# Up and pooled-gate blocks of a hybrid decoder layer as seven block products instead of eight

## The chip, the cores and the metric

The kernel runs on one core of a Trainium2 chip. The metric is device time in microseconds (us), the median of several executions. All rows below come from one profiled execution of the kernel before.

## The reference

One layer of a decoder is run for 512 prompt tokens and 8 samples of 4 tokens (544 tokens in all, `NT`), in float32. What matters here is the first half of the layer, where everything is fed by one projection of `u`:

```
u = x * (1 + scale(c)) + shift(c)
z, xbc, dt, q, k, v, ig, fg, og, up, gl = split(u @ w_in)
A: y_ssd  = rms_norm(ssd_scan(silu(conv(xbc)), dt) * silu(z))
B: y_m    = head_norm(mlstm_scan(q, k, v, ig, fg)) * sigmoid(og)
C: y_pool = (mean over trailing windows 2/4/8/16 of up, minus up) @ pool_w * pool_scale
merged = g0 * (y_ssd @ w_br_ssd) + g1 * (y_m @ w_br_mlstm) + g2 * (y_pool @ w_br_pool),  g = sigmoid(gl)
x = layer_norm(ALPHA * x + (1 + gate) * (merged @ w_out))
```

Then follows a mixture of experts, which the change does not touch. The states of scan, convolution and pooling are outputs too.

## The kernel before

Activations lie feature by token: `uT` is 128 partitions x 8 tiles x 544 tokens. Weights come in blocks of 256 output columns (1 MB each) through a ring of four slots (`ring`, loaded by SP when the block four places earlier is done). `ORDER` is the list of blocks as TensorE takes them.

There are two ways to multiply a block. The dense one (`dense_part`) takes 8 tiles of the inner dimension x 2 halves of the columns x 2 halves of the tokens: 32 matmuls, which the profile shows as 64 records. The other one (`fast_part`) cuts weights and activations into 2 x 2 corners and makes seven products of 4 matmuls (8 records each, 56 in all) named P1, p6, P2, p7, p5, Q4, p3. It needs sums of the activations' corners (`F5, F6, F7, F3`, made once by VectorE, counted in `forms_ready`), sums of the weights' corners (`sum_weights`: four additions on GpSimd for each block, counted in `weight_sums`), and five additions on VectorE after the products (`fast_second`, `fast_part3`, `fast_c22`, `fast_c21`, `fast_c12`, counted in `sums_out`) and two evacuations on ScalarE (`fast_keep`, `fast_c11`). In the order P1 p6 P2 p7 p5 Q4 p3 the product p7 goes into the bank of p6, so it waits for `fast_second`; P2 waits for `fast_keep`.

Before the change the blocks of z, xbc, q, k, v, og, two of the three gates and one branch go the fast way. The four `up` blocks and the four `gate2` blocks go the dense way.

The stage that the change is about is the scan of branch A. It has eight steps (`STEPS`: four chunks of 128 tokens x two groups). In each step TensorE transposes inputs (`ssd_in`), waits for weights that VectorE and ScalarE have made from them, and multiplies (`ssd_mid`, `ssd_back`); between these pieces stand blocks of other work (`fill`): in steps 0 to 3 the `up` blocks, in step 4 the first gate block, in step 5 the pooled branch's own small matrix (`pool_linear`, eight pieces), in step 6 the first block of its output projection, in step 7 the second gate block. Meanwhile GpSimd makes the window means of two `up` tiles at a time (`pooled(g)`, g = 0 to 3; each ends by raising `pool_d`); pieces 6 and 7 of `pool_linear` wait for `pool_d` = 4. GpSimd takes its instructions in the order in which they are written.

Ahead of the scan GpSimd stores the convolution's state (`conv_p`, `conv_s`); all plain stores count in one semaphore, `stored`, by 16 each.

Three places outside of the scan are touched too. In the input stage ScalarE evacuates the first xbc block's corner (`fast_c11("xbc", 0)`) behind five exponentials of gate rows (`row_exponentials`) and the SiLU of z (`z_rest(1)`); the next block's P1 waits for that corner. Near the end of the mixers, `row_pieces(n)` on VectorE takes pieces of the conditioning rows out of two alternating banks, and TensorE's next spread (`ada_spread`) waits for the bank. And the squares for the norm of branch A (`SQ`) and the sums of `u` for q, k, v have places of their own.

## Time and profile before

| what | value |
|---|---|
| time, median of 3 | 1346.94 us (1345.51 to 1347.34) |
| the profiled execution, its own time | 1347.89 us |
| its span, first to last instruction | 1345.7 us |
| TensorE (PE) busy | 1256.1 us, 93% |
| VectorE (DVE) busy | 637.3 us, 47% |
| ScalarE (ACT) busy | 247.4 us, 18% |
| GpSimd (POOL) busy | 347.1 us, 26% |
| mean granted clock of TensorE | 0.984 |

The shares are over the whole span and its stages have different limits; busy matmuls overlap a little, so the start of one group to the start of the next is its cost. A row of the time line reads: start in us, length in us, engine, line, operation, output and inputs with shapes, count; in brackets the idle time of the engine just before it and what ended it. The profiled time is 2.2 us above its span and 0.95 us above the median.

### The profile page before, as it was taken

What the parts mean: (1) busy time and instruction counts of PE and PEld (TensorE: products, weight loads), DVE (VectorE), ACT (ScalarE), POOL (GpSimd) and SP (SyncE); (2) the same over time, 40 slices, a digit from 0 to 9 for tenths busy, and PEclk for the clock granted to TensorE, in tenths of its full rate; (3) what the DMA queues carried; (4) which work ended last, traced back from release to release, by engine and by line L of the source; (5) the groups of instructions that cost most, each with busy time, mean ns of one, the idle gap of its engine ahead of it and who ended that gap; (6) DMA issues with size and microseconds to landing.
All of it is one profiled execution on the core that took longest, in us unless ns stands there. A gap on an engine that the chain in (4) does not pass through costs nothing.

```text
span 1345.7 us, 15197 instructions
## 1 busy us (share of the span) xinstructions
PE 1256.1 (93%) x5860; PEld 911.0 (68%) x5860; DVE 637.3 (47%) x1158; ACT 247.4 (18%) x399; POOL 347.1 (26%) x350
## 2 busy tenths in 40 slices
PE   5989999999999999999999999998999989999954
PEld 2667888877877888888887777766668644444421
DVE  0768565555447132236566566563464581111117
ACT  1221221121111010012222222320100111111114
POOL 0434325980002243431111044441200010000020
PEclk9989999999999999999999999999999999999987
DMA  9711332122524212223122355548660546999933
GB/s 389 281 69 65 102 93 86 59 96 66 190 91 157 94 63 94 92 107 85 45 87 50 136 172 188 189 150 319 249 255 33 207 172 222 342 340 356 326 127 124
DMA packets 46615, 214.26 MB, mean 159 GB/s; under 512 B 5457, under 2 KB 19121, under 8 KB 32329
## 3 DMA queue, kind: packets, MB, share of 16 engines
q1 hardware_dynamic: 32720, 158.18, 32.8%
q0 software_dynamic: 13824, 55.13, 11.6%
q8 instruction: 46, 0.75, 0.2%
q14 instruction: 25, 0.20, 0.0%
HBM read 181.60 MB, written 32.05 MB: 159 GB/s over the span
## 4 chain that ended last, share of the span: by engine, by line
PE 76%; DVE 11%; DMA 9%; ACT 2%; issue 1%; POOL 0%; SPq 0%; DVEq 0%; ACTq 0%; POOLq 0%
PE PS L819 30%; PE PS L759 17%; PE PS L1339 5%; PE PS L1240 4%; DMA proj<-in_wexp 3%; PE PS L1357 3%; DMA ring<-in_wstream 2%; DMA ring<-in_wexp 2%; DMA G<-in_rowv 1%; PE PS L1184 1%; PE PS L923 1%; PE PS L954 1%; PE PS L837 1%; DVE proj L1907 1%; PE PS L1114 1%
## 5 line engine op out<-in xcount | busy, mean ns | idle before, releaser
L819 PE MATMUL PS<-uT,ring 128*128 128x272 f32 x736 | 185.7, 397 | 2.9 <-ACT merged L1426 2.9
L819 PEld LDWEIGHTS PS<-uT,ring 128*128 128x128 f32 x736 | 139.4, 191 | 34.2 <-issue 6.2
L759 PE MATMUL PS<-proj,ring 128*128 128x272 f32 x512 | 121.5, 393 | 1.6 <-ACT proj L1529 1.6
L759 PE MATMUL PS<-uT,ring 128*128 128x272 f32 x512 | 120.7, 393 | 0.0
L759 PEld LDWEIGHTS PS<-uT,ring 128*128 128x128 f32 x512 | 96.4, 190 | 23.9 <-issue 5.2
L759 PEld LDWEIGHTS PS<-proj,ring 128*128 128x128 f32 x512 | 96.3, 190 | 22.9 <-ACT proj L1529 2.1
L551 POOL TENSOR_TENSOR shared<-ring 128x512 f32<-128x512 f32 x16 | 20.4, 1275 | 225.2 <-PE PS L819 175.8
L819 PE MATMUL PS<-proj,ring 128*128 128x272 f32 x288 | 73.6, 401 | 3.2 <-DVE proj L1798 1.6
L1339 PE MATMUL PS<-proj,work 128*128 128x512 f32 x160 | 71.9, 603 | 4.2 <-DMA proj<-in_wexp 4.2
L551 POOL TENSOR_TENSOR work<-ring 128x512 f32<-128x512 f32 x22 | 29.5, 1341 | 168.5 <-PE PS L819 168.4
L819 PEld LDWEIGHTS PS<-proj,ring 128*128 128x128 f32 x288 | 55.1, 193 | 17.3 <-issue 6.0
L551 POOL TENSOR_TENSOR work<-work,ring 128x512 f32<-128x512 f32 x44 | 60.7, 1380 | 1.9 <-POOL ring L551 0.2
L2478 DVE TENSOR_TENSOR work<-work,PS 128x256 f32<-128x256 f32 x16 | 6.7, 422 | 112.5 <-ACT work L1701 111.4
L1240 PE MATMUL PS<-ring,merged 128*128 128x256 f32 x256 | 57.3, 381 | 0.0
L1339 PEld LDWEIGHTS PS<-proj,work 128*128 128x128 f32 x160 | 30.1, 194 | 39.5 <-issue 36.0
L707 POOL DMA_INDIRECT work<-u_rows,ridx x16 | 15.8, 989 | 150.6 <-PE PS L1330 125.1
L1240 PEld LDWEIGHTS PS<-ring,merged 128*128 128x128 f32 x256 | 47.9, 190 | 7.5 <-issue 1.3
L551 POOL TENSOR_TENSOR ring<-ring 128x512 f32<-128x512 f32 x38 | 51.6, 1357 | 0.0
L819 PE MATMUL PS<-G,shared 128*128 128x272 f32 x192 | 50.2, 401 | 0.0
L819 PE MATMUL PS<-work 128*128 128x272 f32 x192 | 47.9, 392 | 0.0
L551 POOL TENSOR_TENSOR shared<-shared,ring 128x512 f32<-128x512 f32 x32 | 44.1, 1378 | 1.3
L819 PE MATMUL PS<-uT,work 128*128 128x272 f32 x176 | 43.9, 392 | 0.0
(512 smaller groups left out, 2037.3 us busy)
## 6 DMA issues: line engine op xcount, KB each, us to landing
ring<-in_wstream SPq DMA_DIRECT2D x79, 1024.0 KB, 5.0
proj<-in_wexp SPq DMA_DIRECT2D x10, 3072.0 KB, 13.3
ring<-in_wexp SPq DMA_DIRECT2D x6, 3072.0 KB, 12.7
expert_rows<-proj SPq DMA_DIRECT2D x16, 512.0 KB, 13.2
proj<-in_caug POOLq DMA_DIRECT2D x10, 514.0 KB, 6.0
out_cm_s<-proj POOLq DMA_DIRECT2D x10, 514.0 KB, 6.9
proj<-in_wstream SPq DMA_DIRECT2D x4, 1024.0 KB, 9.6
expert_rows<-proj POOLq DMA_DIRECT2D x1, 4096.0 KB, 14.3
```

The source lines that it names most:

```text
L551: g_.tensor_tensor(dst, x, y, ALU.add).then_inc(weight_sums, 1)
L707: pool.indirect_dma_start(X3[b % NBUF], None, u2rows, bass.IndirectOffsetOnAxis(ap=ridx[:, b:b + 1], axis=0)).then_inc(x_got[b % NBUF], 16)
L759: last = mm(acc(mi)[:, h, :], wblk(b % RING, kt, mi), rhs[:, kt, h * HALF:(h + 1) * HALF], start=kt == 0, stop=kt == KT - 1)
L819: last = mm(PS[:, bank, 0:HALF], w[:, q, :], t[:, q, :], start=new and q == 0, stop=q == 3, skip_group_check=True)
L837: last = mm(PS[32 * j:32 * j + 32, ada_bank(n), 0:256], cTs[:, kt, :], (ahead(b) if b < RING else ring[:, b % RING, :])[:, kt * 256:(kt + ...
L923: last = mm(PS[:, 4, (h - 8 * g) * 64:(h - 8 * g + 1) * 64], Es[:, h * P:(h + 1) * P], xdt[:, h * 64:(h + 1) * 64], start=True, stop=True)
L954: last = mm(acc(n % 2)[:, h, :], ring[:, b0 % RING, (g * 2 + k) * 256 + m * P:(g * 2 + k) * 256 + m * P + P], upt[:, 2 * g + k, h * HALF:( ...
L1114: last = mm(PS[:, 4 + j, 0:257], qs[:, (2 * h + k) * P:(2 * h + k + 1) * P], CT[:, h, k, :], start=False, stop=k == 1)
L1184: mm(PS[:, 5 + m % 3, 0:257], km[32 * r:32 * r + 32, jh, k * P:(k + 1) * P], vs[32 * r:32 * r + 32, :], start=True, stop=True, tile_positi ...
L1240: last = mm(PS[:, 2 * (c % 2) + i // 2, i % 2 * 256:i % 2 * 256 + 256], merged[:, kt, t0:t0 + P], ring[:, b % RING, kt * 256:(kt + 1) * 25 ...
L1339: last = mm(PS[:, 2, :], XT3[b % NBUF][:, kt, :], E3[b % NBUF][:, kt * 512:(kt + 1) * 512], start=kt == 0, stop=kt == KT - 1)
L1357: last = mm(PS[:, 4 + n, :], HT3[b % NBUF][:, f * P:(f + 1) * P], E3[b % NBUF][:, 4096 + f * 1024 + n * 512:4096 + f * 1024 + (n + 1) * 51 ...
```

## The change

The `up` and `gate2` blocks join the fast list as `MID_BLOCKS`, in the order of the scan steps, between the input blocks and q, k, v. For that

- the sums of `u` move: F7 is from the start on written over the corner of `uT` that nothing else reads after the gate rows' matmul (so `make_forms` waits for `gates_psum`), and F5, F6, F3 are copied into `G` once the stores from `G` are done (three copies on VectorE behind a wait for `stored` = 80, ahead of the scan). All later blocks use these; the sums of `u` for q, k, v and their copies are gone.
- GpSimd makes the weights' sums for the eight blocks: those of `up` 0 and 1 ahead of the scan, and one block's ahead of each of the first three `pooled(g)`. Odd `up` blocks have a second set of places (`odd_sums`), so that the sums of a block can be made while the one before is in use.
- VectorE makes the five additions of each block inside the scan's steps. ScalarE's copies of whole halves (`up_half`, `gate_half`) become `fast_keep`, `fast_c11` and, for gates, `scan_sigmoids`.
- the squares lie in the work buffer; `fast_c11("xbc", 0)` stands ahead of `row_exponentials`; each block's third `row_pieces` stands at the end of the block before.

```diff
+MID_BLOCKS = [("up", i) for i in range(4)] + [("gate2", i) for i in range(4)]
+FAST_BLOCKS = IN_BLOCKS + MID_BLOCKS + QKV_BLOCKS + SCAN_BLOCKS + BR1_BLOCKS
...
 def sum_weights(name, i):        # GpSimd
+                before_ = FAST_BLOCKS[n - 2] if name == "up" and i > 1 else FAST_BLOCKS[n - 1]
                 pool.wait_ge(w_loaded[b % RING], 16 * (b // RING))
+                if name == "up" and i < 2:
+                    before_ = IN_BLOCKS[-1]
+                    pool.wait_ge(group_done, after(*before_, "p3"))
                 if n:
-                    pool.wait_ge(group_done, after(*FAST_BLOCKS[n - 1], "p5"))
+                    pool.wait_ge(group_done, after(*before_, "p5"))
...
             pool.wait_ge(stored, n_stored[0])
+            pool.wait_ge(rows_copied, 48)
+            pool.wait_ge(tok_ready, 4)
+            sum_weights("up", 0)
+            sum_weights("up", 1)
...
             def pooled(g):
-                pool.wait_ge(up_copied, 2 * g + 2)
+                pool.wait_ge(c11_out, FAST["up", g] + 1)
+                pool.wait_ge(sums_out, SUMS * (FAST["up", g] + 1))
...
             for g in range(4):
+                if g < 3:
+                    sum_weights(*MID_BLOCKS[g + 2])
                 pooled(g)
+            sum_weights("gate2", 1)
...
 def fill(s, part):               # TensorE, inside the scan
-                if part == 0:
+                if name != "br2":
+                    fast_part(name, i, rhs, *((0, 8), (8, 12), (12, FAST_UNITS))[part])
+                elif part == 0:
                     dense_half(name, i, rhs, 0)
...
             fast_keep("xbc", 0)   # ScalarE
+            fast_c11("xbc", 0)
             row_exponentials()
             z_rest(1)
-            fast_c11("xbc", 0)
...
             fast_third("z", 3)    # VectorE
+            dve.wait_ge(stored, 80)
+            dve.wait_ge(rows_copied, 48)
+            for k in (0, 1, 3):
+                do(v.tensor_copy(scan_forms[k], in_forms[k]), forms_ready)
...
             for s in range(NS):
+                x = MID_BLOCKS[s] if s < 5 else MID_BLOCKS[5] if s == 7 else None
                 ssd_inputs(s)
                 ssd_exponents(s)
+                if 1 <= s <= 5:
+                    fast_c12(*MID_BLOCKS[s - 1])
                 if s == 7:
                     merge_half(2, 1)
+                if x:
+                    fast_second(*x)
                 ssd_weights(s)
+                if x:
+                    fast_part3(*x)
                 ssd_results(s)
+                if x:
+                    fast_c22(*x)
                 ssd_finish(s)
+                if x:
+                    fast_c21(*x)
...
             for i in range(4):    # VectorE, last branch
                 if i:
-                    row_pieces(N_ADA_FIRST + 3 * i - 2)
                     row_pieces(N_ADA_FIRST + 3 * i - 1)
...
                     row_pieces(N_ADA_FIRST)
+                if i < 3:
+                    row_pieces(N_ADA_FIRST + 3 * i + 1)
```

The order on two engines, as it stands in the built programs. First GpSimd, from the two stores of the convolution's state to the first `pooled`, before; L528 is a store, L602 and L603 begin `pooled(0)`, and `stored` in the brackets is the count of landed stores.

```order
L528 DMA out_conv_p<-merged 1536x1x3 [waits conv_tail]
L528 DMA out_conv_s<-merged 1536x1x32
L528 DMA out_pool_p<-proj 128x2x15 [waits phist_loaded,conv_silu,up_copied,conv_pre,stored]
L528 DMA out_pool_s<-proj 128x2x32
L602 MEMSET merged 128x2x15
L603 COPY merged<-proj 128x2x512 [waits pool_step]
```

The same place in the change; L554 is an addition of `sum_weights`, in three sets of four, for `up` 0, 1 and 2.

```order
L531 DMA out_conv_p<-merged 1536x1x3 [waits conv_tail]
L531 DMA out_conv_s<-merged 1536x1x32
L554 TENSOR_TENSOR shared<-ring 128x512 [waits w_loaded2,group_done,tok_ready,rows_copied,stored]
L554 TENSOR_TENSOR shared<-shared,ring 128x512 [waits weight_sums]
L554 TENSOR_TENSOR ring<-ring 128x4x128
L554 TENSOR_TENSOR shared<-shared,ring 128x512 [waits group_done,weight_sums]
...
L554 TENSOR_TENSOR shared<-ring 128x512 [waits w_loaded0,phist_loaded,group_done,conv_silu,conv_pre]
...
L531 DMA out_pool_p<-proj 128x2x15 [waits sums_out,c11_out]
L531 DMA out_pool_s<-proj 128x2x32
L614 MEMSET merged 128x2x15
```

Twelve additions now stand between the conv stores and `pooled(0)`, the first of them behind `stored`, and four more ahead of each of `pooled(1)` and `pooled(2)`. Next VectorE, from the last block of the input stage (z block 3) to the first inputs of the scan (L1979), before.

```order
L1790 TENSOR_TENSOR proj<-PS,proj 128x272 [waits group_done,conv_pre]
L1798 TENSOR_TENSOR proj<-PS,proj 128x272 [waits group_done,sums_out]
L1954 COPY xsC<-proj 128x64 [waits tok_ready,conv_silu,sums_out]
L1955 COPY xs<-proj 128x1280 [waits dve_step]
L1807 TENSOR_TENSOR proj<-PS,proj 128x272 [waits group_done,xs_ready]
L1812 TENSOR_TENSOR proj<-PS,proj 128x272 [waits group_done,sums_out]
L1979 TENSOR_TENSOR work<-PS,tg 128x512 [waits ssd_xb,z_silu,sums_out]
```

And in the change, where the scan's first inputs are L1996.

```order
L1803 TENSOR_TENSOR proj<-PS,proj 128x272 [waits group_done,conv_pre]
L1811 TENSOR_TENSOR proj<-PS,proj 128x272 [waits group_done,sums_out]
L1962 COPY G<-proj 128x1088 [waits rows_copied,stored,sums_out]
L1962 COPY G<-proj 128x1088 [waits forms_ready] x2
L1971 COPY xsC<-proj 128x64 [waits tok_ready,conv_silu,forms_ready]
L1972 COPY xs<-proj 128x1280 [waits dve_step]
L1820 TENSOR_TENSOR proj<-PS,proj 128x272 [waits group_done,xs_ready]
L1825 TENSOR_TENSOR proj<-PS,proj 128x272 [waits group_done,sums_out]
L1996 TENSOR_TENSOR work<-PS,tg 128x512 [waits ssd_xb,z_silu,sums_out]
```

Three copies behind the wait for `stored` now stand ahead of the two copies, of the last two sums of z block 3 and of the scan's inputs. On ScalarE, from the first xbc block's kept corner (L1420 before, L1445 in the change) to the exponentials of the rows, before.

```order
L1420 COPY merged<-PS 128x272 [waits sums_out,group_done]
L1463 ACT_TABLE_LOAD
L1463 ACTIVATE G<-G 16x544 [waits row_dve]
L1464 ACTIVATE G<-G 16x544 [waits act_step]
L1465 ACTIVATE G<-G 4x544 [waits act_step]
```

And in the change.

```order
L1445 COPY merged<-PS 128x272 [waits sums_out,group_done]
L1451 ACTIVATE merged<-PS 128x272 [waits sums_out,group_done]
L1488 ACT_TABLE_LOAD
L1488 ACTIVATE G<-G 16x544 [waits row_dve]
L1489 ACTIVATE G<-G 16x544 [waits act_step]
```

The corner's evacuation (L1451) has moved ahead of the load of the exponential's table and of the five exponentials.

## Rows read from the trace of the kernel before

**Rows 1.** The page, busy time by engine, share of the span and instructions.

```profile
PE 1256.1 (93%) x5860; PEld 911.0 (68%) x5860; DVE 637.3 (47%) x1158; ACT 247.4 (18%) x399; POOL 347.1 (26%) x350
```

**Rows 2.** Time line of PE: `ssd_mid(0)`, and two products of a fast block.

```profile
200.50 2.00 PE L923 MATMUL PS<-work 128*128 128x64 f32 x16 [0.77 <-DVE work L1996]
...
439.13 2.00 PE L819 MATMUL PS<-uT,ring 128*128 128x272 f32 x8
440.97 2.00 PE L819 MATMUL PS<-work 128*128 128x272 f32 x8
```

**Rows 3.** Time line of POOL: first instruction of each `pooled`, last of the first and fourth.

```profile
213.26 0.74 POOL L528 DMA_DIRECT2D out_pool_p<-proj  x1 [32.72 <-ACT proj L1522]
...
227.92 0.91 POOL L627 TENSOR_TENSOR proj<-merged,proj 128x32 f32<-128x32 f32 x2
231.48 0.82 POOL L528 DMA_DIRECT2D out_pool_p<-proj  x1 [2.65 <-ACT proj L1522]
...
251.21 0.79 POOL L528 DMA_DIRECT2D out_pool_p<-proj  x1 [0.61 <-POOL proj L627]
...
275.43 0.79 POOL L528 DMA_DIRECT2D out_pool_p<-proj  x1 [0.61 <-POOL proj L627]
...
300.12 0.59 POOL L627 TENSOR_TENSOR proj<-merged,proj 128x32 f32<-128x32 f32 x2
```

**Rows 4.** Time line of PE, step 5: pieces 6 and 7 of `pool_linear`.

```profile
308.11 3.90 PE L954 MATMUL PS<-proj,ring 128*128 128x272 f32 x16 [1.24 <-ACTq L1532]
```

**Rows 5.** Time line of PE, input stage: first P1 of xbc 1, then p3 of xbc 2.

```profile
94.74 3.96 PE L819 MATMUL PS<-uT,ring 128*128 128x272 f32 x8 [2.93 <-ACT merged L1426]
...
123.01 2.07 PE L819 MATMUL PS<-proj,ring 128*128 128x272 f32 x8 [1.19 <-DVE merged L1798]
```

**Rows 6.** Time line of DVE, input stage: third sum of xbc 0, first of xbc 1.

```profile
88.67 0.44 DVE L1790 TENSOR_TENSOR merged<-PS,merged 128x272 f32<-128x272 f32 x1
...
101.70 0.44 DVE L1783 TENSOR_TENSOR proj<-PS,proj 128x272 f32<-128x272 f32 x1 [7.76 <-PE PS L819]
```

**Rows 7.** Time line of ACT, input stage: row exponentials, and the table load behind them.

```profile
88.62 0.66 ACT L1463 ACTIVATE G<-G 16x544 f32<-16x544 f32 x1 [6.72 <-DVEq L1878]
...
92.04 1.28 ACT L1455 ACT_TABLE_LOAD   x1
```

**Rows 8.** Busy time in two stretches, then PEclk, DMA share and GB/s.

```profile
94.00:100.80 6.80, 6.06 (x14) 4.58 (x15) 0.00 (x0) 0.98 (x3) 0.00 (x0) 0.50 0.28 119
930.20:933.60 3.40, 3.40 (x8) 2.56 (x9) 0.00 (x0) 0.00 (x0) 2.53 (x4) 0.51 0.63 229
```

**Rows 9.** Time line of POOL: the store of the convolution's sample state is issued.

```profile
179.45 1.08 POOL L528 DMA_DIRECT2D out_conv_s<-merged  x1
```

**Rows 10.** DMA issues, 175 to 200 us: KB each, median us from issue to landing.

```profile
out_conv_s<-merged POOLq DMA_DIRECT2D x1, 192.0 KB, 14.3
```

**Rows 11.** Source view of DVE's copies of sums of `u`: ns min/median/max.

```profile
L2120 DVE COPY G<-work x2: 726/726/726, 517.8 to 530.6; 128x1088 f32<-128x1088 f32 x2
```

**Rows 12.** Time line of DVE: step 0's first input, step 1's last exponent.

```profile
192.96 0.69 DVE L1979 TENSOR_TENSOR work<-PS,tg 128x512 f32<-128x512 f32 x1 [0.78 <-ACT proj L1458]
...
212.92 0.69 DVE L1990 TENSOR_SCALAR work<-work 128x1024 f32<-128x1024 f32 x1
```

**Rows 13.** Source view of `sum_weights`: ns min/median/max, one of its five forms.

```profile
L551 POOL TENSOR_TENSOR work<-work,ring x44: 1259/1273/2310, 47.6 to 579.8; 128x512 f32<-128x512 f32 x44
```

**Rows 14.** Time line of DVE: F5 and F7 of `u`, POOL idle, then POOL adding.

```profile
44.42 1.29 DVE L1772 TENSOR_TENSOR proj<-uT 128x1088 f32<-128x1088 f32 x1
...
48.71 2.24 DVE L1774 TENSOR_TENSOR proj<-uT 128x1088 f32<-128x1088 f32 x1
```

**Rows 15.** Time line, last branch: a conditioning copy, a row piece.

```profile
926.07 0.37 ACT L1434 COPY G<-PS 128x256 f32<-128x256 f32 x1 [3.60 <-PE PS L837]
...
928.39 0.41 DVE L2313 SCALAR_TENSOR_TENSOR gs<-PS,gs 32x256 f32<-32x256 f32 x1
```

**Rows 16.** Time line of PE, last branch: the spread that waits.

```profile
928.95 0.67 PE L848 MATMUL PS<-G,C 128*128 128x256 f32 x2 [2.98 <-DVE gs L2313]
```

More of the change, by code:

```diff
@@ L226, in program @@
         no_rows = proj[:, 28:30, :].rearrange("p a t -> p (a t)")[:, 0:D]
-        SQ = [G[:, i, :] for i in (0, 1, 4, 6)]
+        SQ = [work[:, a:a + NT] for a in (0, 2048, 7168, 7712)]
+        inv_sd = work[:, 1028:1028 + NT]
         cpad = merged[:].rearrange("p a t -> p (a t)")
@@ L258, in program @@
         late_sums = [shared[:, a:a + 512].rearrange("p (q n) -> p q n", q=4) for a in (0, 512, 1024)]
+        odd_sums = [t.rearrange("p (q n) -> p q n", q=4) for t in (work[:, 7168:7680], work[:, 7680:8192], G[:, 2, 0:512])]
         br1_out = work[:, 0:2 * NT].rearrange("p (m t) -> p m t", m=2)
@@ L323, in forms_of @@
         def forms_of(name, i):
-            if (name, i) in SCAN_BLOCKS:
-                return scan_forms
-            return {"qkvo": qkv_forms, "br1": br1_forms}.get(name, in_forms)
+            return {"z": in_forms, "xbc": in_forms, "br1": br1_forms}.get(name, scan_forms)
         def sums_of(name, i):
-            return late_sums if (name, i) in SCAN_BLOCKS + BR1_BLOCKS else in_sums
+            if (name, i) in IN_BLOCKS:
+                return in_sums
+            return odd_sums if name == "up" and i % 2 else late_sums
         def out_tile(name, i, m):
@@ L565, in sum_weights @@
                 if n:
-                    pool.wait_ge(group_done, after(*FAST_BLOCKS[n - 1], "Q4"))
+                    pool.wait_ge(group_done, after(*before_, "Q4"))
                 add(XT4, XT2, quarter(b, 1, 0))
@@ L639, in _ @@
             store(ssd_p, sT)
+            sum_weights("gate2", 2)
             for n in range(4):
+                if n == 2:
+                    sum_weights("gate2", 3)
                 pool.wait_ge(ssd_updone, n + 1)
@@ L778, in fast_part @@
                 wide = order is SERIES_WIDE
-                formed = {"z": 0, "xbc": 0, "br1": 11}.get(name, 8 if (name, i) in SCAN_BLOCKS else 4)
+                formed = {"z": 0, "xbc": 0, "br1": 7}.get(name, 4)
                 for u in range(first, last_):
@@ L1507, in _, with scan_sigmoids @@
             z_rest(3)
-            def gate_half(b, i):
-                n = 8 * MERGES.index(b) + i
-                act.wait_ge(group_done, done(f"gate{b}", i // 2, i % 2))
-                if n >= 2:
-                    act.wait_ge(gate_used, n - 1)
-                nc.scalar.activation(halves(gs[:, i % 2, :]), acc(i % 2), ACT.Sigmoid,
-                                     bias=vv("gate_b", 8 * b + i)).then_inc(gate_ready, 1)
-                act.wait_ge(gate_ready, n + 1)
-                act.sem_inc(acc_free[i % 2], 1)
-            def up_half(i):
-                act.wait_ge(group_done, done("up", i // 2, i % 2))
-                nc.scalar.copy(halves(upt[:, i, :]), acc(i % 2)).then_inc(up_copied, 1)
-                act.wait_ge(up_copied, i + 1)
-                act.sem_inc(acc_free[i % 2], 1)
+            def scan_sigmoids(name, i):
+                n = FAST[name, i]
+                act.wait_ge(c11_out, n + 1)
+                act.wait_ge(sums_out, SUMS * (n + 1))
+                for m in range(2):
+                    t = out_tile(name, i, m)
+                    if name == "qkvo":
+                        nc.scalar.activation(t, t, ACT.Sigmoid).then_inc(og_ready, 1)
+                    else:
+                        nc.scalar.activation(t, t, ACT.Sigmoid, bias=vv("gate_b", 8 * int(name[-1]) + 2 * i + m)).then_inc(gate_ready, 1)
             def pool_half(i):
@@ L2092, in _ @@
                     merge_half(2, 3 + n)
-            F5, F6, F7, F3 = qkv_forms
-            do(v.tensor_tensor(F5, corner(uT, 0, 1), corner(uT, 1, 1), ALU.subtract), forms_ready)
-            do(v.tensor_tensor(F6, corner(uT, 0, 0), F5, ALU.subtract), forms_ready)
-            do(v.tensor_tensor(F3, corner(uT, 1, 0), F6, ALU.subtract), forms_ready)
+            fast_c22("gate2", 3)
+            fast_last("gate2", 3)
             for i in range(1, KT):
@@ L2099, in _ @@
                 do(v.tensor_tensor(SQ[0], SQ[0], SQ[1 + (i - 1) % 3], ALU.add), sq_added)
-            dve.wait_ge(group_done, done("gate2", 3, 1))
-            do(v.tensor_tensor(F7, corner(uT, 0, 1), corner(uT, 0, 0), ALU.subtract), forms_ready)
             merge_half(2, 6)
```

95 lines of the change are left out of this document (49 added, 46 removed).

## Prediction

> **What bounds the kernel now.** I read the page first: TensorE is busy for 93% of the span [rows 1], so what counts is how many products it makes and where it waits. Then its waits in order of time, with the neighbours' time lines beside each. A product of a fast block starts 1.84 us after the one before it (439.13 to 440.97, [rows 2]); I use 1.83, the mean of several in a row. A dense block is eight such pieces, a fast one seven, so each of the eight blocks can give back 1.83 us, 14.7 us in all. Whether it does depends on who sets the pace in the scan, and there three things have to be read together: when GpSimd is done with its four `pooled` [rows 3], when TensorE asks for the last of them [rows 4], and when the first step gets its weights [rows 2].
>
> GpSimd's four `pooled` run almost back to back from 213.26 to 300.71 (300.12 + 0.59). By the starts they take 15.6 (to 227.92 + 0.91), 19.7, 24.2 and 25.3 us. TensorE comes to pieces 6 and 7, which need the fourth, at 308.11 [rows 4], and what it waits for there is ScalarE. GpSimd thus has 7.4 us to spare, no more.
>
> I sum against the profiled execution (1347.89 us, 0.95 above the median) and take that 0.95 off at the end.
>
> **Input stage: -4.7.** TensorE waits 2.93 us at 94.74 for the corner of xbc block 0 [rows 5]. ScalarE could have evacuated it at 89.2, when the third sum is done (88.67 + 0.44) [rows 6], but first makes five exponentials, 88.62 to 92.04, and z's SiLU [rows 7]. From 94.0 to 100.8 the clock is granted at 0.50, its lower level of 1.2 GHz [rows 8]: another 3.4 us. Moved ahead, the corner is done at 89.6 and P1 need not wait. But TensorE cannot keep all of it: at 123.01 it waits again, for VectorE [rows 5], whose chain of convolution taps runs without a gap from 101.70 [rows 6] to there. That chain's start waits for the corner that ScalarE keeps of xbc block 1. In the new order: corner to 89.6, table 1.28 [rows 7], exponentials 3.42 to 94.3, table 1.28 and two SiLUs of about 1.0 together, keep 0.4: 97.0. So the chain starts 4.7 us earlier. VectorE's F7 now waits for the gate rows' matmul; some of that goes into a wait of VectorE that stands right behind, and I charge 0.6, an estimate. GpSimd's additions fall on less of the shorter chain, for which I give back 0.6. Bounds: -7.5 (2.93 + 3.4 + 1.19) and -2.5 (the chain slowed by 1.6 us more). This carries through to the scan, whose times below are counted as if it had not happened.
>
> **The start of step 0: late by 9.0, and half clock, 1.7.** VectorE's three copies wait for `stored` = 80, that is for the landing of the conv store, issued at 179.45 [rows 9] and landed 14.3 us later [rows 10], at 193.75. Before, nothing that TensorE needed waited for it. Behind the copies stand, in VectorE's queue, two more copies, the last two sums of z block 3 (for whose SiLU the scan's inputs wait) and those inputs. Three copies of 0.73 [rows 11] make 2.2; the two others, of 64 and 1280 columns, 1.1 by the same rate; the sums 0.95 (0.44 each [rows 6]); ScalarE's SiLU 0.7 (the wait of 0.78 in rows 12): inputs from 198.7 instead of 192.96 [rows 12]. From there to `ssd_mid(0)` it was 7.54 us (200.50 [rows 2]); now 6.26, since the table of the exponential (1.28) no longer waits for the exponents. That is 205.0 with GpSimd quiet. It is not: its eight additions for `up` 0 and 1 start at the same landing and take 10.2 us by their median of 1.27 [rows 13]. VectorE's subtraction of 128x1088 takes 1.29 alone and 2.24 beside such additions [rows 14], 0.95 more. Eight operations of VectorE between the landing and the weights read SBUF alone; if each pays that, 7.6 us. I take 4.5, as the additions end before the last of them. So `ssd_mid(0)` starts at 209.5 (bounds 205.0 and 212.6), 9.0 late. TensorE does the first four products of `up` 0 within that time, with waits; after such a wait of 2.93 us it got the lower clock [rows 5, 8], so I add one stretch of 3.4 us at half clock, 1.7 us (0 to 3.4).
>
> By the Trainium skill, page "SBUF — State Buffer", section "SBUF: two separate sides", VectorE and GpSimd take a shared pair of ports as an exclusive lock, and the second blocks for the whole instruction of the first. Rows 14 show 0.95 of 1.27 us, so most of that. By the page each of the eight operations would lose up to 1.27 us, 10.2 together, and the sum below would be 5.7 higher; I go by the rows.
>
> **GpSimd's chain: +14.8 at piece 6, with the above.** `pooled(0)` now waits for the last sum of `up` 0, which VectorE makes behind step 1's exponents. Before, these ended 13.1 us after `ssd_mid(0)` began (212.92 + 0.69 [rows 12] less 200.50); with two more sums of 0.47 ahead of `pooled(0)`, 14.1. So it starts at 209.5 + 1.7 + 14.1 = 225.3. Then 15.6, the additions for `up` 3 (5.1), 19.7, a wait, the additions for gate block 0 (5.1), 24.2, 25.3. The wait: those last additions need the fifth product of `up` 3, which TensorE reaches 56.6 us after `ssd_mid(0)` (its own pieces at the durations of before, 1.83 shorter per block), plus 0.5 for late weights: 268.3, where GpSimd is ready at 265.7: 2.6. Sum 97.6: the fourth `pooled` ends at 322.9. TensorE by itself would be there at about 309. Pieces 6 and 7 begin 14.8 later than at 308.11, and what the four `up` blocks and gate block 0 saved, 9.2 us, has gone into that wait of some 13 us.
>
> The 0.5 is an estimate for the steps: on VectorE's way from `ssd_back` to the next weights stands one more sum of 0.44 (two others lie under ScalarE's exponential), and TensorE's time between them is one piece, 1.83, shorter. Before, TensorE waited for such weights in step 0 alone, 0.77 us [rows 2]; I take 0 to 3 for the bounds.
>
> **The wait itself: +1.7**, one stretch of 3.4 us at half clock behind it, as in rows 8 (0 to 3.4).
>
> **Gate blocks 1 to 3: -4.5.** 3 x 1.83 = 5.5. In block 3 the fourth product waits for a sum that stands behind four decays of VectorE, for 1.0 (0 to 1.6). GpSimd's sums for them lie in time that it idles now.
>
> **Last branch: -4.1.** At 928.95 TensorE waits 2.98 us for the row piece that ends at 928.80 [rows 15, 16], behind four merges. Moved ahead of them it ends by 924.7; TensorE then needs only ScalarE's copy, done at 926.44 [rows 15], and goes on at 926.55: -2.4. The 3.4 us at half clock behind the wait [rows 8] go too: -1.7 (or 0).
>
> Squares and the sums for q, k, v cost and give nothing: TensorE does not wait there.
>
> **Sum:** -4.7 + 14.8 + 1.7 - 4.5 - 4.1 = +3.2, 1351.1; in the median's terms 1350.1, say 1350.
>
> **The rivals.**
> *The store is not late (faster).* Data may land sooner than the count of 16 says. If the copies go at 188.5, the inputs start at 193.0, and `ssd_mid(0)` at 199.3 + 3.8 (four of eight operations beside GpSimd) = 203.1. Then `pooled` ends at 314.8, +6.7 at piece 6, and the sum is -4.7 + 6.7 + 1.7 - 4.5 - 4.1 = -4.9: 1342. It decides if `ssd_mid(0)` starts before 205.3. For it: GpSimd waits for the same count before, unseen. Against: the row has a landing, not a guess. 0.20.
>
> *Ports cost more (slower).* All eight operations pay, +3.1; the lower clock lasts 6.8 us as in rows 8, +1.7; and the additions within the chain take 6.6 instead of 5.1, +3.0 for two: 1358. For it: additions of up to 2.31 us [rows 13]. Against: most are at 1.27. It decides once `ssd_mid(0)` lies beyond 211. The port rule of the Trainium skill cited above points this way. 0.20.
>
> *Nothing in sum.* The change does less than it says in the scan, but the input stage keeps 6.5 and the fourth `pooled`, alone during the wait, is 1.5 faster: 1347. 0.18.
>
> The first forecast has 0.42, and a range of its own of 1346 to 1354.
>
> **How the numbers follow.** 0.2% (2.7 us) is about what a measurement of this kernel can tell from no change: slower means over 1349.6, faster under 1344.2. Of the main case 0.27 lies above, 0.15 within. With the rivals: slower 0.27 + 0.20 + 0.02 = 0.49; same 0.15 + 0.13 = 0.28; faster 0.20 + 0.03 = 0.23. The range 1341 to 1359 reaches from the first rival to the second.
>
> **What would show it.** In the new profile: VectorE idle from about 187 to the landing ahead of three copies; `ssd_mid(0)` some 18 us behind the last product of z block 3; TensorE waiting ten microseconds or more for GpSimd ahead of pieces 6 and 7; no wait of 2.9 us and no half clock at xbc block 1; no 2.98 us in the last branch. The prediction is wrong if TensorE meets pieces 6 and 7 without waiting for GpSimd: then the blocks' saving of 9.2 us is kept, and the kernel is faster.

## The result and the profile after

The changed kernel takes 1358.7 us (median of 5, 1356.94 to 1361.27) against 1347.34 us for the kernel before: a ratio of 1.0078 (95% interval 1.0059 to 1.0098), so slower by some 11 us. The profiled execution took 1360.95 us with a span of 1359.2, 13.4 longer than the span before (1359.15 less 1345.72). The page's busy times, to be held against [rows 1]:

```profile
PE 1250.8 (92%) x5796; PEld 902.0 (66%) x5796; DVE 671.4 (49%) x1194; ACT 245.7 (18%) x405; POOL 392.7 (29%) x382
```

TensorE makes 64 records fewer and is busy for 5.3 us less, but the span is longer all the same: it waits more. To see where, I set the start of the same instruction in both traces side by side. What the difference gains or loses between two lines happened between them.

| place (first instruction) | before | after | later by |
|---|---|---|---|
| end of the input stage (row transposes) | 137.85 | 136.38 | -1.5 |
| `ssd_mid(0)` | 200.50 | 209.23 | +8.7 |
| pieces 6 and 7 of `pool_linear` | 308.11 | 325.49 | +17.4 |
| last inputs of step 7 | 329.02 | 348.16 | +19.1 |
| sample update 0, behind gate block 2 | 390.15 | 405.63 | +15.5 |
| norm's mean, behind gate block 3 | 464.80 | 482.35 | +17.6 |
| samples of the second scan, head 0 | 770.55 | 790.05 | +19.5 |
| output projection, behind the last branch | 987.12 | 1002.33 | +15.2 |
| first product behind the last gather | 1308.91 | 1322.63 | +13.7 |

TensorE's time line at the places of [rows 2, 4, 5] and at the waits around them:

```profile
90.92 2.07 PE L837 MATMUL PS<-proj,ring 128*128 128x272 f32 x8 [1.88 <-DVE merged L1811]
...
119.86 3.04 PE L837 MATMUL PS<-proj,ring 128*128 128x272 f32 x8 [3.04 <-DVE merged L1811]
...
195.60 3.66 PE L837 MATMUL PS<-G,shared 128*128 128x272 f32 x8 [2.83 <-POOL shared L554]
202.53 3.79 PE L837 MATMUL PS<-uT,ring 128*128 128x272 f32 x8 [3.27 <-ACT proj L1445]
...
209.23 1.94 PE L941 MATMUL PS<-work 128*128 128x64 f32 x16
...
242.72 2.07 PE L837 MATMUL PS<-uT,ring 128*128 128x272 f32 x8 [1.74 <-DVE proj L1796]
...
301.49 3.74 PE L977 MATMUL PS<-proj,ring 128*128 128x272 f32 x8 [4.77 <-DVE gs L1825]
...
325.49 5.67 PE L977 MATMUL PS<-proj,ring 128*128 128x272 f32 x16 [6.89 <-POOLq L640]
...
433.34 2.07 PE L837 MATMUL PS<-uT,ring 128*128 128x272 f32 x8 [3.68 <-DVE gs L1796]
```

The wait for the corner of xbc 0 at 94.74 [rows 5] is gone, but the one for VectorE's chain has grown from 1.19 to 3.04, and a wait of 0.39 ahead of it (at 89.73 before) to 1.88. Pieces 6 and 7 wait 6.89 for `pool_d` (line 640 is GpSimd's). GpSimd's time line, for [rows 3]:

```profile
223.80 0.75 POOL L531 DMA_DIRECT2D out_pool_p<-proj  x1 [4.15 <-DVE proj L1796]
...
239.04 2.03 POOL L554 TENSOR_TENSOR work<-ring 128x512 f32<-128x512 f32 x1 [0.24 <-POOL proj L639]
...
246.13 0.81 POOL L531 DMA_DIRECT2D out_pool_p<-proj  x1
...
270.79 1.30 POOL L554 TENSOR_TENSOR shared<-ring 128x512 f32<-128x512 f32 x1 [5.37 <-PE PS L837]
...
276.32 0.79 POOL L531 DMA_DIRECT2D out_pool_p<-proj  x1
...
299.58 0.79 POOL L531 DMA_DIRECT2D out_pool_p<-proj  x1 [0.67 <-POOL proj L639]
...
323.54 1.84 POOL L639 TENSOR_TENSOR proj<-merged,proj 128x32 f32<-128x32 f32 x2
```

The first `pooled` starts at 223.80, the fourth ends at 325.38: 101.6 us, with the additions for `up` 3 (239.04 to 246.13) and, behind a wait of 5.37, those for gate block 0 inside. VectorE's time line at the start of the tap chain ([rows 6]), at the landing ([rows 10, 11]), in step 2, and in the decays of the samples' state:

```profile
98.15 0.44 DVE L1796 TENSOR_TENSOR proj<-PS,proj 128x272 f32<-128x272 f32 x1 [1.01 <-ACT proj L1445]
...
191.96 5.25 DVE L1962 COPY G<-proj 128x1088 f32<-128x1088 f32 x3 [6.56 <-DMA out_conv_s<-merged]
197.23 1.14 DVE L1971 COPY xsC<-proj 128x64 f32<-128x64 f32 x1
198.41 1.85 DVE L1972 COPY xs<-proj 128x1280 f32<-128x1280 f32 x1
...
242.81 2.24 DVE L2013 TENSOR_TENSOR work<-work 128x1024 f32<-128x1024 f32 x1 [0.24 <-ACT work L1572]
...
419.26 6.81 DVE L2105 TENSOR_TENSOR proj<-proj,exl 128x512 f32<-128x512 f32 x4
...
429.86 2.87 DVE L2105 TENSOR_TENSOR proj<-proj,exl 128x512 f32<-128x512 f32 x4
432.76 0.44 DVE L1796 TENSOR_TENSOR gs<-PS,gs 128x272 f32<-128x272 f32 x1
```

The copies wait for the conv store, as forecast. But the three copies take 5.25 instead of the 2.2 forecast, and the same four decays 6.81 at 419.26, where GpSimd adds weights, and 2.87 at 429.86, where it doesn't. Last, the stretches of half clock, in the form of [rows 8] (PEclk is the third number from the end):

```profile
120.80:124.20 3.40, 3.40 (x9) 2.53 (x9) 1.11 (x3) 0.00 (x0) 1.57 (x4) 0.50 0.23 35
...
202.70:206.10 3.40, 3.40 (x8) 2.19 (x8) 3.28 (x4) 1.08 (x1) 1.14 (x1) 0.51 0.00 0
...
322.20:329.00 6.80, 3.52 (x8) 2.70 (x9) 3.04 (x2) 0.00 (x0) 6.33 (x6) 0.50 0.00 0
783.00:786.40 3.40, 3.40 (x9) 2.59 (x8) 1.36 (x5) 1.51 (x2) 1.74 (x4) 0.50 0.89 282
```

### The profile page after: what moved, and what is told of

The parts are those of the page before. It is cut to its first block, busy times and chain, and to the rows that moved or that the text cites. A ratio compares the mean times of both kernels' runs of the same rounds, so it can differ in the third digit from the quotient of the medians.

```text
span 1359.2 us, 15219 instructions
## 1 busy us (share of the span) xinstructions
PE 1250.8 (92%) x5796; PEld 902.0 (66%) x5796; DVE 671.4 (49%) x1194; ACT 245.7 (18%) x405; POOL 392.7 (29%) x382
## 4 chain that ended last, share of the span: by engine, by line
PE 67%; DVE 15%; DMA 10%; POOL 5%; issue 2%; ACT 1%; SPq 0%; DVEq 0%; POOLq 0%; ACTq 0%
PE PS L837 33%; PE PS L777 8%; PE PS L1364 5%; PE PS L1265 4%; DMA proj<-in_wexp 4%; DMA ring<-in_wstream 3%; PE PS L1382 3%; PE PS L1209 1%; POOL merged L622 1%; DMA out_conv_s<-merged 1%; DVE proj L1920 1%; DMA ring<-in_wexp 1%; PE PS L855 1%; PE PS L941 1%; PE PS L1139 1%
## 5 line engine op out<-in xcount | busy, mean ns | idle before, releaser
L837 PE MATMUL PS<-uT,ring 128*128 128x272 f32 x1008 | 254.4, 397 | 11.3 <-DVE proj L1796 4.0
L837 PEld LDWEIGHTS PS<-uT,ring 128*128 128x128 f32 x1008 | 191.2, 192 | 57.4 <-issue 14.7
L554 POOL TENSOR_TENSOR shared<-ring 128x512 f32<-128x512 f32 x34 | 44.8, 1316 | 347.1 <-PE PS L837 290.0
L837 PE MATMUL PS<-G,shared 128*128 128x272 f32 x480 | 125.6, 404 | 2.8 <-POOL shared L554 2.8
L837 PEld LDWEIGHTS PS<-G,shared 128*128 128x128 f32 x480 | 91.1, 193 | 27.7 <-issue 6.2
L554 POOL TENSOR_TENSOR shared<-shared,ring 128x512 f32<-128x512 f32 x68 | 94.1, 1383 | 2.7
L837 PE MATMUL PS<-G,ring 128*128 128x272 f32 x256 | 64.2, 394 | 2.9 <-DVE gs L1811 2.9
L554 POOL TENSOR_TENSOR ring<-ring 128x512 f32<-128x512 f32 x46 | 61.0, 1327 | 0.0
L837 PE MATMUL PS<-uT,shared 128*128 128x272 f32 x240 | 61.0, 394 | 0.0
L837 PEld LDWEIGHTS PS<-G,ring 128*128 128x128 f32 x256 | 47.8, 190 | 13.8 <-issue 4.5
L837 PEld LDWEIGHTS PS<-uT,shared 128*128 128x128 f32 x240 | 45.3, 190 | 10.3 <-issue 1.3
L1364 PE MATMUL PS<-ring,work 128*128 128x512 f32 x96 | 42.4, 595 | 0.4 <-DMA ring<-in_wexp 0.4
## 6 DMA issues: line engine op xcount, KB each, us to landing
expert_rows<-proj POOLq DMA_DIRECT2D x1, 4096.0 KB, 14.3
```

The costliest lines, as they stand in the source:

```text
L554: g_.tensor_tensor(dst, x, y, ALU.add).then_inc(weight_sums, 1)
L837: last = mm(PS[:, bank, 0:HALF], w[:, q, :], t[:, q, :], start=new and q == 0, stop=q == 3, skip_group_check=True)
L1364: last = mm(PS[:, 2, :], XT3[b % NBUF][:, kt, :], E3[b % NBUF][:, kt * 512:(kt + 1) * 512], start=kt == 0, stop=kt == KT - 1)
```

## Experiments

My theory: the landing of the store makes step 0 late, GpSimd's chain with the added sums hands that on to pieces 6 and 7 and swallows what the products save; and GpSimd's additions slow VectorE. The rivals: VectorE's five sums for each block pace the steps by themselves; or TensorE's own lateness decides at pieces 6 and 7. Nine kernels; every ratio is to the kernel before, run beside them.

**own_sem2: the store on its own count.**

```diff
-            store(conv_p, tail[:, :, 0:3])
-            store(conv_s, tail[:, :, 3:35])
+            pool.dma_start(conv_p, tail[:, :, 0:3]).then_inc(up_copied, 16)
+            pool.dma_start(conv_s, tail[:, :, 3:35]).then_inc(up_copied, 16)
...
+            pool.wait_ge(up_copied, 32)      # ahead of pooled
-            dve.wait_ge(stored, 80)
+            dve.wait_ge(stored, 48)
```

> The changed kernel, with the two conv stores counted on a semaphore that nothing else uses there, which only GpSimd's pooled waits for: the copies of the sums of u and GpSimd's sums for up 0 and 1 no longer wait for the landing of the conv store. Store theory (that landing makes step 0 late, and GpSimd's chain hands the delay on whole to pieces 6 and 7): ssd_mid(0) starts at 200 to 203 instead of 209.2, the first pooled at 214 to 217 instead of 223.8, pieces 6 and 7 at 316 to 319 instead of 325.5; time 1349 to 1352. Rival, the steps' own pace (VectorE paces the steps, and what is gained at step 0 goes into other waits): pieces 6 and 7 at most 4 us earlier; time 1354 or more.

1346.91 us, ratio 1.0010 (0.9997 to 1.0023): below the 1349 to 1352 expected, with the places as expected or up to 0.4 earlier. TensorE:

```profile
199.64 1.94 PE L942 MATMUL PS<-work 128*128 128x64 f32 x16
...
294.43 3.49 PE L978 MATMUL PS<-proj,ring 128*128 128x272 f32 x8 [5.61 <-DVE gs L1826]
...
315.81 6.58 PE L978 MATMUL PS<-proj,ring 128*128 128x272 f32 x16 [4.51 <-POOLq L641]
```

`ssd_mid(0)` is 9.6 earlier, and pieces 6 and 7 are 9.7 earlier: the delay was handed on whole. One count shared by stores that have nothing to do with each other cost this kernel some 9 us by the ratios (1.0078 to 1.0010); the medians are 11.8 apart, but the kernel before, too, ran 2.4 faster beside own_sem2 (1344.99) than beside the changed kernel (1347.34).

**no_first_sums: step 0 without GpSimd's additions.**

```diff
+                if (name, i) in (("up", 0), ("up", 1)):      # only counted, not added
+                    pool.wait_ge(group_done, after(*before_, "Q4"))
+                    ...
+                    return
                 add(XT1, quarter(b, 0, 0), quarter(b, 0, 1))
```

> The changed kernel without GpSimd's additions for up 0 and up 1 (left out: their products read zeros instead; GpSimd clears the tiles earlier). The landing of the conv store still ends the wait of VectorE's three copies. Port theory (additions of GpSimd slow VectorE's operations in SBUF): the three copies take 2.2 to 2.4 us instead of 5.25, the copies for the samples 1.1 instead of 3.0, and ssd_mid(0) starts 4 to 6 us earlier, at 203 to 205. Rival: the copies are slow for another reason (the store's own traffic), and ssd_mid(0) stays within 1.5 us of 209.

1351.48 us, ratio 1.0038 (1.0025 to 1.0052). VectorE:

```profile
190.23 2.53 DVE L1972 COPY G<-proj 128x1088 f32<-128x1088 f32 x3 [7.07 <-DMA out_conv_s<-merged]
192.79 0.20 DVE L1981 COPY xsC<-proj 128x64 f32<-128x64 f32 x1
193.02 0.83 DVE L1982 COPY xs<-proj 128x1280 f32<-128x1280 f32 x1
```

The same copies behind the same landing: 2.53, 0.20 and 0.83 instead of 5.25, 1.14 and 1.85. `ssd_mid(0)` starts at 201.84, earlier than expected, since the input stage of this run also ended 2.1 earlier. Between the end of the input stage and it the kernel before has 62.65 us; here it is 4.9 more, in the changed kernel 10.2 more. The additions cost 5.3 at this place. VectorE alone accounts for it: from the start of the three copies to the first sum of `up` 0, for which the product ahead of `ssd_mid(0)` waits, it takes 14.8 in the changed kernel (191.96 to 206.74) and 9.1 here (190.23 to 199.34). TensorE's two stretches of half clock there are not in it: the product at 202.53 ends at 206.3, and TensorE then waits 1.00 for that sum.

**no_chain_sums: GpSimd's chain without the added sums.** As above, for `up` 3, gate block 0 and gate block 3.

> The changed kernel without GpSimd's four additions each for up 3, gate block 0 and gate block 3 (left out: the products that use them read old data; everything else is done). GpSimd theory (its chain sets pieces 6 and 7): the fourth pooled ends 15 us earlier or more, TensorE's 6.9 us wait ahead of pieces 6 and 7 and the two stretches of half clock behind it are gone; pieces 6 and 7 at 318 or before. Port theory for gate block 3 (VectorE's four decays took 6.8 us beside GpSimd's additions, 2.9 alone, and that made TensorE's 3.7 us wait): decays back at 2.9, the wait at most 1. Time 1344 to 1348. Rival, VectorE's steps: TensorE itself comes to pieces 6 and 7 at 318 because VectorE's five sums for each block pace the steps; then only the 6.9 us go and the half clock stays, and the wait in gate block 3 is one of order in VectorE's queue and stays above 2: 1350 or more.

1347.99 us, ratio 1.0019 (0.9999 to 1.0039). TensorE:

```profile
300.86 3.97 PE L980 MATMUL PS<-proj,ring 128*128 128x272 f32 x8 [6.92 <-DVE gs L1828]
...
321.00 3.90 PE L980 MATMUL PS<-proj,ring 128*128 128x272 f32 x16 [1.24 <-ACTq L1555]
...
425.10 2.07 PE L840 MATMUL PS<-uT,ring 128*128 128x272 f32 x8 [1.68 <-DVE gs L1799]
```

GpSimd is out of the way: its first addition behind the fourth `pooled` starts at 311.96 instead of 325.62, and pieces 6 and 7 wait for ScalarE as before the change [rows 4]. They are only 4.5 earlier, though, later than I had expected: TensorE's own next wait is close behind. That is 6.92 us ahead of the second piece of `pool_linear`, for the last sum of gate block 0, which VectorE makes behind step 5's inputs and exponents. Without the additions, with the four `pooled` in place, steps 1 and 2 of the scan take 17.7 and 17.6 instead of 19.1 and 19.9. In gate block 3 the decays take 2.87 and the wait falls from 3.68 to 1.68; what is left of it is order. I had expected the fourth `pooled` 15 earlier or more (it ends 13.7 earlier), pieces 6 and 7 at 318 or before (321.0) and at most 1 of wait in gate block 3 (1.68).

**own_c12: that sum first.** own_sem2, and

```diff
+                if s == 5:
+                    fast_c12(*MID_BLOCKS[4])
                 ssd_inputs(s)
                 ssd_exponents(s)
-                if 1 <= s <= 5:
+                if 1 <= s <= 4:
                     fast_c12(*MID_BLOCKS[s - 1])
...
-                sample_decay(n)
                 if n == 3:
                     fast_second("gate2", 3)
                     fast_part3("gate2", 3)
+                sample_decay(n)
```

> own_sem2 with two more edits of order in VectorE's queue: the last sum of gate block 0 ahead of step 5's inputs and exponents, and the two sums of gate block 3 ahead of the fourth decays. GpSimd theory: TensorE's wait of 4.8 us ahead of the second piece of pool_linear goes, but pieces 6 and 7 still wait for the fourth pooled, so up to there nothing is gained over own_sem2 (within 2 us), and gate block 3 gives 2 to 3: 1346 to 1350. Rival: TensorE's own lateness sets pieces 6 and 7, and the 4.8 us and the half clock behind it come back there: 1342 to 1345.

1346.89 us, ratio 1.0014 (1.0003 to 1.0025), no different from own_sem2. TensorE:

```profile
315.54 5.40 PE L978 MATMUL PS<-proj,ring 128*128 128x272 f32 x16 [11.58 <-POOLq L641]
...
420.30 2.07 PE L838 MATMUL PS<-uT,ring 128*128 128x272 f32 x8 [0.84 <-DVE gs L1797]
...
429.33 2.07 PE L838 MATMUL PS<-G,ring 128*128 128x272 f32 x8 [2.03 <-DVE gs L1812]
```

The wait of 5.61 is gone, and the one for GpSimd has grown from 4.51 to 11.58: pieces 6 and 7 stand where they stood. So with the sums in it GpSimd's chain decides, and TensorE's lateness lay under it. In gate block 3 the wait moved too: 0.84 and, four products later, 2.03.

**quiet_scan: the steps without GpSimd.** own_sem2, with `pooled` reduced to its stores and the additions for `up` 2, `up` 3 and gate block 0 only counted.

> own_sem2 without GpSimd's arithmetic in the scan's first five steps (left out: the four pooled but for their stores, and the additions for up 2, up 3 and gate block 0; the products read old data). In own_sem2 the steps from ssd_mid(1) to ssd_mid(4) took 19.2, 19.9 and 19.4 us, no shorter than before the change (18.5, 19.4, 19.4), though TensorE makes 1.83 us less in each. Port theory (GpSimd's work beside VectorE's exponents and weights holds the steps back): VectorE's multiplication of the weights falls from 2.2 to 3.0 us to 1.23, TensorE's waits in these steps fall below 1 us in sum for each step, and they take 17.2 to 18.0. Rival, more sums in VectorE's queue: the waits stay and the steps take 18.8 or more. Both: no wait for GpSimd ahead of pieces 6 and 7. Time by ports 1331 to 1337, by the rival 1337 to 1342.

1333.95 us, ratio 0.9908 (0.9884 to 0.9931). VectorE's multiplication of the weights, own_sem2 first:

```profile
233.25 2.24 DVE L2014 TENSOR_TENSOR work<-work 128x1024 f32<-128x1024 f32 x1 [0.24 <-ACT work L1573]
...
271.79 2.96 DVE L2014 TENSOR_TENSOR work<-work 128x1024 f32<-128x1024 f32 x1 [0.24 <-ACT work L1573]
```

and quiet_scan:

```profile
229.14 1.23 DVE L2021 TENSOR_TENSOR work<-work 128x1024 f32<-128x1024 f32 x1 [0.24 <-ACT work L1580]
```

The busy times from `ssd_mid(1)` to `ssd_mid(2)` and from there to `ssd_mid(3)` (stretch and its length, then PE, PEld, DVE, ACT, POOL) for own_sem2:

```profile
216.40:235.50 19.10, 17.06 (x86) 13.67 (x84) 13.71 (x18) 2.10 (x4) 17.64 (x20) 1.00 0.26 84
235.50:255.40 19.90, 18.05 (x87) 14.18 (x87) 14.85 (x20) 2.10 (x4) 18.55 (x22) 1.00 0.26 82
```

and for quiet_scan:

```profile
214.50:231.20 16.70, 16.70 (x87) 13.98 (x86) 10.50 (x18) 2.11 (x4) 1.47 (x2) 1.00 0.29 99
231.20:248.70 17.50, 17.50 (x89) 14.30 (x88) 11.87 (x20) 2.11 (x4) 1.44 (x2) 1.00 0.31 94
```

Before the change the first four steps take 18.6, 18.5, 19.4 and 19.4; here 16.7, 16.7, 17.5 and 17.6, each shorter by the full product of 1.83. In own_sem2 they take 16.7, 19.2, 19.9 and 19.4. The same 18 and 20 operations of VectorE cost 13.7 and 14.9 beside GpSimd, 10.5 and 11.9 without it. In steps 1 to 3 of own_sem2 TensorE waits for VectorE alone: for the block's first sum (1.76, 1.27, 0.27) and for the weights (0.32, 0.57, 1.04); in quiet_scan it waits for neither. The rival is out: five more sums hold nothing up by themselves; GpSimd beside them does. Both kinds of GpSimd's work are left out here; no_chain_sums leaves out the additions alone and gets most of it back in steps 1 and 2.

**quiet_input: the tap chain without GpSimd.** The changed kernel, the additions for xbc 1 to 3 only counted.

> The changed kernel without GpSimd's additions for xbc 1, 2 and 3 (left out: their products read the sums of an earlier block). Port theory for the input stage (in the changed kernel VectorE's chain of taps is stretched by GpSimd's additions, TensorE waits 3.0 us for it at 119.9 and gets half clock behind that): the taps of three operations take 2.4 us each instead of 3.2 to 5.0, the wait falls below 1 us, no half clock there, and the end of the input stage comes 4 to 6 us earlier than in the changed kernel; time 1353 to 1355. Rival: the chain is too long by itself for the earlier TensorE, the wait stays above 2 us with its half clock, and the stage ends less than 2 us earlier: 1357 or more.

1354.84 us, ratio 1.0059 (1.0034 to 1.0084). VectorE's taps (three operations each), first the changed kernel:

```profile
105.26 3.21 DVE L1920 SCALAR_TENSOR_TENSOR proj<-merged,V,proj 128x511 f32<-128x511 f32 x3
...
113.77 4.99 DVE L1920 SCALAR_TENSOR_TENSOR proj<-proj,V 128x511 f32<-128x511 f32 x3
```

then quiet_input:

```profile
100.57 2.32 DVE L1924 SCALAR_TENSOR_TENSOR proj<-merged,V,proj 128x511 f32<-128x511 f32 x3
...
108.94 2.32 DVE L1924 SCALAR_TENSOR_TENSOR proj<-proj,V 128x511 f32<-128x511 f32 x3
```

The wait at 119.86 and its half clock are gone, and the stage ends at 129.56: 6.8 earlier than in the changed kernel, and 4.4 earlier than in the earliest of the runs that have all of its input code (133.98, below). So what bounds this stage, too, is VectorE beside GpSimd. What the whole kernel gains by it is not clear: 3.9 by the medians, but the intervals of the two ratios overlap.

**before_af: two moves by themselves.** The kernel before, with `fast_c11("xbc", 0)` and the `row_pieces` moved as in the change.

> The kernel before, with two edits of the change alone: ScalarE's corner of xbc block 0 ahead of the row exponentials, and the row pieces of the last branch ahead of the merges. If VectorE's chain limits the input stage and F7's later place costs nothing: -1.3 to -2 there, as in the whole change. If the later F7 took the rest of the forecast gain: -3 to -5 there. The row pieces: -4.4 up to the first weights behind the branch, as in the whole change. Sum if nothing is given back later: 1341 to 1342.5. Rival: the later stretch of half clock that the changed kernel showed behind the branch (1.7 us) comes with the earlier start, and 1343 to 1345 is left.

1343.18 us, ratio 0.9982 (0.9966 to 0.9998). The row pieces give 4.5 up to the output projection (+1.1 to -3.4 against before), and 1.6 of it goes right behind that, into half clock at 989.2 to 992.6: the rival's case. The corner gives 0.4, less than either of my expectations: the wait comes back, with the half clock beside it (118.8 to 125.6).

```profile
119.76 3.96 PE L819 MATMUL PS<-proj,ring 128*128 128x272 f32 x8 [4.17 <-DVE merged L1798]
```

**gate_only and gate_three: three blocks instead of eight.** From the changed kernel: `MID_BLOCKS` holds gate blocks 1 to 3 alone, `up` and gate block 0 go the dense way as before, no sums of weights stand ahead of or within the `pooled`, VectorE makes the forms of `u` anew in step 5, and its two sums in gate block 3 stand ahead of the fourth decays. In gate_only F7 lies over its corner of `u` from the start, so that the dense blocks read F7 there; gate_three keeps it in a tile of its own until step 5.

```diff
-MID_BLOCKS = [("up", i) for i in range(4)] + [("gate2", i) for i in range(4)]
+MID_BLOCKS = [("gate2", i) for i in range(1, 4)]
...
                 ssd_weights(s)
+                if s == 5:
+                    dve.wait_ge(stored, 80)
+                    dve.wait_ge(rows_copied, 48)
+                    dve.wait_ge(group_done, done("gate2", 0))
+                    make_forms(uT, scan_forms)
```

> The changed kernel with the four up blocks and gate block 0 dense again, as before (no additions of GpSimd ahead of or within its pooled chain, no copies of the sums of u ahead of step 0: VectorE makes the three sums anew in step 5), gate blocks 1 to 3 by seven products, and in gate block 3 VectorE's two sums ahead of the fourth decays. If the five blocks cost more than they give: step 0 and pieces 6 and 7 as before the change less what the input stage gains, gate blocks 1 to 3 give 1.8 each, the wait of 3.7 in block 3 falls below 1.5: 1335 to 1339. Rival: what is gained ahead of the second scan is given back by waits and half clock behind it: 1341 to 1344.

> The kernel gate_only once more with the seventh form of u in a tile of its own until step 5, where VectorE makes all four forms anew: up blocks and gate block 0 dense as before the change, gate blocks 1 to 3 by seven products, VectorE's two sums of gate block 3 ahead of the fourth decays. Same theory and rival as there: 1335 to 1339, or 1341 to 1344. If the place of F7 matters in the input stage (it is as before the change here), that stage gives up to 1 us more than in gate_only in a run with the same clock.

gate_only 1337.03 us, ratio 0.9942 (0.9920 to 0.9963); gate_three 1336.28 us, ratio 0.9930 (0.9912 to 0.9948), the best version here that computes everything. TensorE of gate_three:

```profile
306.62 3.90 PE L964 MATMUL PS<-proj,ring 128*128 128x272 f32 x16 [1.24 <-ACTq L1556]
...
409.89 2.07 PE L829 MATMUL PS<-uT,ring 128*128 128x272 f32 x8 [0.85 <-DVE gs L1803]
...
418.93 2.07 PE L829 MATMUL PS<-G,ring 128*128 128x272 f32 x8 [2.03 <-DVE gs L1818]
```

Pieces 6 and 7 stand 1.5 ahead of [rows 4], which is the input stage's gain. Gate blocks 1 and 2 give 1.8 each; block 3 loses 1.5, for its two waits of 0.85 and 2.03 are more than the product. Block 3 dense beside fast 1 and 2 was not tried: F7 lies over `u` by then. Here the row pieces give next to nothing up to the output projection (0.15), with half clock from 923.3 to 926.7; so gate_three's 0.7% is not the blocks' alone: they give 2.1 in this trace, and the two moves by themselves gave 0.2% (before_af). F7's place has no price that shows: the first taps of the chain start at 98.10 with F7 in a tile of its own, and at 97.85 and 98.07 with it over its corner (own_sem2, own_c12).

## Why the prediction came out as it did

The sign was right, and the time lies in the range, at its upper edge. The likeliest case (1346 to 1354) did not come; the time is that of the rival "ports cost more" (1358), but mostly not by its terms. Term by term, from the table above:

| term | forecast | profile |
|---|---|---|
| input stage | -4.7 | -1.5 |
| pieces 6 and 7, by GpSimd's chain | +14.8 | +18.9 |
| half clock behind that wait | +1.7 | +1.8 |
| gate blocks 1 to 3 | -4.5 | -1.6 |
| half clock in the second scan's samples | none | +1.9 |
| last branch | -4.1 | -4.3 |
| behind it | none | -1.8 |
| sum | +3.2 | +13.4 |

**Right, and shown.** The landing holds up VectorE's copies and GpSimd's sums; what it costs at step 0 reaches pieces 6 and 7 whole (own_sem2). GpSimd's chain decides there (own_c12), and it does so by its added sums: without them pieces 6 and 7 wait for ScalarE again (no_chain_sums). Half clock behind the wait and the last branch came within 0.2 of their sizes.

**Right by luck.** Counted from the end of its own input stage, the first `pooled` starts where the working had it (225.3 against 223.80 + 1.47), but by errors that cancel: the additions beside VectorE cost 5.7 instead of 4.5, `pooled(0)` came 14.6 behind `ssd_mid(0)` instead of 14.1, and the 1.7 of half clock that I had added did not lie on the path (see no_first_sums).

**Input stage, the step that failed most clearly.** I took the half clock of [rows 8] as gone with the wait at 94.74. But I had written myself that TensorE cannot keep it all: what it did not keep became one longer wait at VectorE's chain, 3.04 here and 4.17 in before_af, and the half clock moved there (1.7). The chain itself starts 3.6 earlier, not 4.7 (98.15 against 101.70 [rows 6]), and is 0.4 longer, not shorter, since GpSimd's additions lie in it as before (quiet_input). I had also misread what its start hangs on: [rows 6] name TensorE (its second product, then at half clock), and only in the new order is it ScalarE's copy. That copy came 1.1 later than I had it, because the sum ahead of the corner stood behind small operations of VectorE beside GpSimd (one took 1.31 instead of 0.18).

And -1.5 is one of two courses that the same input code took. In the changed kernel, own_sem2, own_c12 and no_chain_sums the stage ended at 136.0 to 137.3; in no_first_sums, quiet_scan and gate_only it ended at 134.0 to 134.3, or 3.5 to 3.9 ahead of before. There VectorE was late for a sum of the block before, TensorE waited some 4 us for it, with half clock behind that wait, and only 1.3 at the chain. In gate_only:

```profile
77.46 3.59 PE L830 MATMUL PS<-proj,ring 128*128 128x272 f32 x8 [4.12 <-DVE proj L1821]
```

So some 2 of the 3.2 that were missing depend on the course that an execution takes; no run settles what decides it.

**GpSimd's chain was mis-sized by 4.1.** The additions for `up` 3 took 7.1 instead of 5.1, those for gate block 0 5.5 instead of 5.1, the wait ahead of them 5.4 instead of 2.6, the four `pooled` together 1.2 less. The wait has a cause that I had priced at 0.5: I let TensorE make its steps 1.83 shorter each, with VectorE's path to the weights longer by one sum. In the trace step 0 got 1.9 shorter and steps 1 to 3 did not get shorter at all, because that path runs through SBUF operations that GpSimd stretches: the multiplication of the weights takes 2.2 to 3.0 instead of 1.23 (quiet_scan). Then comes a wait that the working does not have: 4.77 at 301.49, for the last sum of gate block 0, which stands behind step 5's inputs and exponents in VectorE's queue (own_c12). TensorE came to pieces 6 and 7 at 318.6 instead of the 309 I had worked out, so it waited 6.89 there, not 13. The wait ended 4.1 later than forecast and was half as long; the "ten microseconds or more" that I had named as the sign were not there.

**Gate blocks.** Blocks 1 and 2 gave 1.8 each, as forecast; block 3 lost 2.1 where I had counted 0.8 gained: 1.0 of wait became 3.68, as the decays ahead of the sum lay beside GpSimd's additions; without these it is 1.68, and the block loses 0.1 (no_chain_sums).

**Ports.** The rival was right in kind and narrow in place: it raised the price at step 0 and inside the chain, while the runs show the same price in every stage where the two engines work together. Its own point of decision, `ssd_mid(0)` beyond 211, was just missed (209.23 + 1.47 = 210.7). Of the 7.8 that it added, the runs show some 3.7: 1.2 of its 3.1 for the eight operations of step 0 (5.7 where I had taken 4.5), 0.1 of its 1.7 for half clock, 2.4 of its 3.0 for the additions in the chain. That the time is 1358 all the same comes from terms that it did not have (the input stage, the wait inside the chain, gate block 3, half clock in the second scan), and is luck.

By the Trainium skill, page "SBUF — State Buffer", section "SBUF: two separate sides", the second of two operations blocks for the whole of the first; this counts VectorE operations that run in a two-port mode, or that have both inputs in SBUF while GpSimd's operation reads SBUF. By that rule I had a sum 5.7 higher, about 1356, nearer to 1358.7 than the sum from rows; but by it the eight operations would have lost up to 10.2 where the trace shows 5.7, so that nearness is luck too. On which operations lose time the trace agrees: the five sums, with one input from PSUM, take 0.44 everywhere.

In the first rival the inputs would start at 193.4 by its own terms, not at 193.0; nothing hangs on it.

**Open.** Behind the last branch the profiles part without a change there: the changed kernel gains 1.8 by the end, own_sem2 5.2, own_c12 1.6. That own_c12 is 3.0 ahead of own_sem2 at the output projection and equal in the median belongs to this; no run settles it.

## What to carry to other kernels

A saving on the busy engine is paid for by the engines that prepare it: price the added GpSimd work not by its own slack alone, but by each VectorE operation between SBUF and SBUF that runs beside it, stage by stage. Give a store a count of its own when something on the path waits for another store of that count. And convert only the blocks whose preparation fits into idle time: with the same two moves, three of the eight blocks made a kernel 0.7% faster, all eight one 0.8% slower; the moves alone gave 0.2%.
